# A two-block transformer layer in float32 halves: the first GEMM of the MLP in paired form, and pooling moved behind the attention

**Profiler page.** The page is one execution under the profiler, slowest core; times in us unless marked ns, Lnnn a source line. Parts: engine busy times, 40 slices in busy tenths (PEclk is TensorE's granted clock), DMA queues, the critical chain, the costliest instruction groups (busy, mean ns, idle before and its releaser), DMA issues.

```text
span 1716.4 us, 27560 instructions
## 1 busy us (share of the span) xinstructions
PE 1696.1 (99%) x10425; PEld 1507.0 (88%) x10425; DVE 1104.2 (64%) x1115; ACT 824.6 (48%) x1072; POOL 55.0 (3%) x53
## 2 busy tenths in 40 slices
PE   9999999999999999999999999999999999999998
PEld 6888888789998999889988998799989988888886
DVE  4544545555777677777777777765565566757654
ACT  6455554544444544454444444444434444444443
POOL 1000000000000000000000000000000001101100
PEclk9999999999999999999999999999999999999999
DMA  8642644466777777777777787656455656565662
GB/s 305 192 147 63 199 148 149 140 210 222 278 271 264 252 250 273 261 258 276 253 249 265 268 283 260 227 172 202 156 163 169 189 180 195 183 190 177 197 207 87
DMA packets 170689, 361.59 MB, mean 211 GB/s; under 512 B 10907, under 2 KB 15579, under 8 KB 170336
## 3 DMA queue, kind: packets, MB, share of 16 engines
q1 hardware_dynamic: 168272, 352.24, 61.9%
q0 software_dynamic: 2032, 7.56, 1.3%
q10 hardware_dynamic: 288, 0.39, 0.1%
HBM read 358.00 MB, written 2.15 MB: 210 GB/s over the span
## 4 chain that ended last, share of the span: by engine, by line
PE 83%; DVE 1%; issue 0%; DVEq 0%; POOL 0%; ACT 0%; ACTq 0%
PE G L636 32%; PE G L653 30%; PE S L667 5%; PE G L667 5%; PE G L670 3%; PE S L670 3%; PE S L653 3%; PE S L623 1%; PE G L642 1%; PE S L986 0%; PE S L979 0%; PE S L966 0%; PE S L940 0%; PE S L951 0%; PE S L955 0%
## 5 line engine op out<-in xcount | busy, mean ns | idle before, releaser
L1259 DVE TENSOR_TENSOR w_lo<-raw,w_hi 128x1024 fp32r<-128x1024 f32 (+2 forms) x576 | 708.1, 1245 | 467.6 <-ACT w_hi L1009 466.2
L1009 ACT ACTIVATE w_hi<-raw 128x1024 fp32r<-128x1024 f32 (+2 forms) x576 | 594.8, 1046 | 586.9 <-PE G L653 230.6
L653 PE MATMUL G<-w_hi,X_pair 128*128 128x512 f32 (+2 forms) x1984 | 607.7, 385 | 2.1 <-DVE w_lo L1259 1.3
L636 PE MATMUL G<-Y_pair,w_hi 128*128 128x256 f32 x3136 | 554.7, 280 | 0.0
L636 PEld LDWEIGHTS G<-Y_pair,w_hi 128*128 128x128 f32 x3136 | 478.4, 188 | 2.8 <-issue 1.9
L653 PEld LDWEIGHTS G<-w_hi,X_pair 128*128 128x128 f32 x1984 | 368.8, 188 | 79.3 <-issue 5.7
L636 PE MATMUL G<-Y_pair,w_lo 128*128 128x256 f32 x1568 | 437.1, 279 | 0.0
L653 PE MATMUL G<-w_lo,X_pair 128*128 128x512 f32 (+2 forms) x992 | 379.6, 383 | 0.0
L636 PEld LDWEIGHTS G<-Y_pair,w_lo 128*128 128x128 f32 x1568 | 294.8, 188 | 0.0
L653 PEld LDWEIGHTS G<-w_lo,X_pair 128*128 128x128 f32 x992 | 186.5, 188 | 35.6 <-issue 0.5
L1272 DVE SCALAR_TENSOR_TENSOR ada_acc<-ada_w,c_silu,ada_acc 128x768 f32<-128x768 f32 x120 | 121.3, 1011 | 0.0
(11 more groups left out here) (292 smaller groups left out, 1269.5 us busy)
## 6 DMA issues: line engine op xcount, KB each, us to landing
raw<-in_w_in SPq DMA_DIRECT2D x144, 512.0 KB, 4.4
raw<-in_w_mlp_in SPq DMA_DIRECT2D x128, 512.0 KB, 5.3
raw<-in_w_mlp_out SPq DMA_DIRECT2D x128, 512.0 KB, 6.5
ada_w<-in_w_ada SPq DMA_DIRECT2D x64, 768.0 KB, 4.8
raw<-in_w_out SPq DMA_DIRECT2D x64, 512.0 KB, 4.3
raw<-in_w_merge SPq DMA_DIRECT2D x64, 512.0 KB, 4.1
raw<-in_w_branch_attn SPq DMA_DIRECT2D x16, 512.0 KB, 4.3
raw<-in_w_branch_pool SPq DMA_DIRECT2D x16, 512.0 KB, 5.7
```

Of the source, the lines that this page charges most:

```text
L636: ins = nc.tensor.matmul(G[:, bank, j // 2, TOK * (j % 2):TOK * (j % 2 + 1)], w[:, s % SPLIT, c, cut], a[:, c0 + c, :], start=first and c ...
L653: ins = nc.tensor.matmul(token_bank(bank, tt)[:, 0:n], a[:, c0 + c, tok], w[:, s % SPLIT, c, 0:n], start=first and c == 0 and k == 0, stop ...
L1009: nc.scalar.activation(w_hi[:, s % SPLIT, :, 0:n], raw[:, k, :, 0:n], ACT.Copy).then_inc(hi_ready, 1)
L1259: nc.vector.tensor_tensor(w_lo[:, s % SPLIT, :, 0:n], raw[:, k, :, 0:n], w_hi[:, s % SPLIT, :, 0:n], ALU.subtract).then_inc(lo_ready, 1)
```

**Old kernel.**

| what | us |
|---|---|
| median of 3 runs (1718.21 to 1719.46) | 1718.66 |
| the profiled execution, its own time | 1718.24 |
| its span, first to last instruction | 1716.4 |
| TensorE busy | 1696.1 (99%) |
| TensorE weight loads busy | 1507.0 (88%) |
| VectorE busy | 1104.2 (64%) |
| ScalarE busy | 824.6 (48%) |
| the costliest group on VectorE, w_lo (line 1259), 576 times | 708.1 |

**Task.**

```python
def squared_relu_mlp(h, w1, w2):                 # w1: 2048 x 8192, w2: 8192 x 2048
    return jnp.square(jax.nn.relu(h @ w1)) @ w2
...
    x = x + token_mixing(h, ...)                 # block 1
    h = rmsnorm(x, norm_mlp[l])
    x = x + squared_relu_mlp(h, w_mlp_in[l], w_mlp_out[l])
...
    proj = h @ w_in                              # block 2, 2048 x 4608
    q, k, v, gate_a, u, gate_p = jnp.split(proj, SPLIT_POINTS, axis=-1)
    y_a = windowed_gqa(q, k, v, rel_table, sink) * jax.nn.silu(gate_a)
    y_p = multiscale_pool(u, w_pool_grp, pool_scale) * jax.nn.silu(gate_p)
    merged = g_a * (y_a @ w_br_attn) + g_p * (y_p @ w_br_pool)
```

**Modification.** Four things change.

1. The first GEMM of the MLP uses `gemm_pair`. Column blocks 0 and 2 go to the four banks of `S`, 1 and 3 to those of `G`. The second GEMM's blocks use `S` for the first two and `G` for the last two.
2. The stage `up{b}` copies the low-half sums with ScalarE (as many elements as the ReLU before), adds the high-half sums to them on VectorE, and squares with the ReLU in one VectorE operation: one VectorE operation more. It uses `x_nf` as its buffer.
3. Since `S` is in use earlier, the transposes of `res_T3` go to `G`, ScalarE's unused output of the squares in `down` goes to `hid`, and the `mod` stage uses the other banks of `G`.
4. In P3 all four `pool` pieces stand behind `win_V3` (slots 45, 46, 47, 49 for 42, 43, 45, 46), `pool_W` goes from slot 48 to slot 53 behind `ya0`, the last operation of a piece writes over `u`, and `w_grp` moves by 16 KB. Its load still waits for the stages ahead of `pool_0`.

```diff
 for _j in range(4):
-    stage("P2", 8 * _j + 7, f"up{_j}", A=1, D=1)
+    stage("P2", 8 * _j + 7, f"up{_j}", A=1, D=2)
...
-    if _g == 3:
-        stage("P3", 42, "pool_0", D=3)
     stage("P3", _s + 5, f"win_S{_g}", P=1, A=1, D=1)
-    if _g == 3:
-        stage("P3", 43, "pool_1", D=4)
     stage("P3", _s + 6, f"win_V{_g}", P=1, D=1)
-stage("P3", 45, "pool_2", D=5)
-stage("P3", 46, "pool_3", D=6)
+stage("P3", 45, "pool_0", D=3)
+stage("P3", 46, "pool_1", D=4)
+stage("P3", 47, "pool_2", D=5)
 stage("P3", 47, "inb5", A=1)
-stage("P3", 48, "pool_W", P=1, A=1, D=1)
+stage("P3", 49, "pool_3", D=6)
 stage("P3", 50, "ya0", A=1, D=2)
+stage("P3", 53, "pool_W", P=1, A=1, D=1)
...
-                    gemm(s, loop, slot, ("Y" if b < 4 else "X", SUB * p, (b + 1) % 2, NW, p == 0, p == 7), 4 if b < 4 else 0)
+                    if b < 4:
+                        gemm_pair(s, loop, slot, "Y", SUB * p, (S_BANKS, G_BANKS)[b % 2], p == 0, p == 7)
+                    else:
+                        gemm(s, loop, slot, ("X", SUB * p, O_BANK[b - 4], NW, p == 0, p == 7))
...
+                    if s == 0:
+                        pe.wait_ge(dve_side, step("D", "down1", 2, i - 1) if i else done("D", "res_T2"))
+                    if i == 0 and s in (6, 7):
+                        pe.wait_ge(dve_side, step("D", "res_T3", s - 5))
+                    if s == 8:
+                        pe.wait_ge(dve_side, step("D", "down3", 2, i - 1) if i else done("D", "res_T3"))
+                    if s in (16, 24, 32, 48):
+                        pe.wait_ge(dve_side, step("D", f"up{0 if s == 16 else 1 if s == 24 else 2 if s == 32 else 3}", 1, i))
...
-                    nc.scalar.activation(hid[:, :, :], G[:, (b + 1) % 2, :, :], ACT.Relu).then_inc(act_side, 1)
+                    nc.scalar.activation(right[:, :, :], halves_of((S, G)[b % 2], 1), ACT.Copy).then_inc(act_side, 1)
...
-                    nc.vector.tensor_tensor(hid[:, :, :], hid[:, :, :], hid[:, :, :], ALU.mult).then_inc(dve_side, 1)
+                    nc.vector.tensor_tensor(right[:, :, :], halves_of((S, G)[int(name[2:]) % 2], 0), right[:, :, :],
+                                            ALU.add).then_inc(dve_side, 1)
+                    dve.wait_ge(dve_side, step("D", name, 1, i))
+                    nc.vector.scalar_tensor_tensor(chunked(hid), right[:, :, :], 0.0, right[:, :, :],
+                                                   ALU.max, ALU.mult).then_inc(dve_side, 1)
...
-                        junk = S[:, 3, :] if k < 2 else src
+                        junk = hid[:, tt, :] if k < 2 else src
...
-                    nc.vector.scalar_tensor_tensor(pl_T[:, 2 * g:2 * g + 2, :], total, 1.0 / POOL_SIZES[g],
-                                                   here[:, :, PAD:PAD + TOK], ALU.mult, ALU.subtract).then_inc(dve_side, 1)
+                    mid = here[:, :, PAD:PAD + TOK]
+                    nc.vector.scalar_tensor_tensor(mid, total, 1.0 / POOL_SIZES[g], mid,
+                                                   ALU.mult, ALU.subtract).then_inc(dve_side, 1)
```

More of the change, by code:

```diff
@@ L434, in program @@
         probs2, at2 = put("probs2", at2, [P, 4, TOK])
-        w_grp, at3 = put("w_grp", X_AT, [P, 4, 2, PGW])
-        pl_T, at3 = put("pl_T", at3, [P, 8, TOK])
+        w_grp, _ = put("w_grp", X_AT + 16 * KB, [P, 4, 2, PGW])
         assert at2 <= X_AT + 32 * KB
@@ L468, in token_bank, with turn_bank @@
             return G[:, bank, tt, :] if bank < 2 else S[:, 2 * (bank - 2) + tt, :]
+        def turn_bank(name, k):
+            return G[:, 1, k, :] if name == "res_T3" else S[:, k % 4, :]
         S_BANKS = [S[:, k, :] for k in range(4)]
@@ L545, in chunked, with halves_of @@
             return tile[:, :, :].rearrange("p a (c q) -> p (a c) q", q=TOK)
+        right = x_nf[:, :, :].rearrange("p a (c q) -> p (a c) q", q=TOK)
+        def halves_of(four, k):
+            banks = S[:, :, :] if four is S else G[:, :, :, :].rearrange("p a b q -> p (a b) q")
+            return banks[:, :, TOK * k:TOK * (k + 1)]
         block = ctx.enter_context(nc.Block())
@@ L709, in loop_waits @@
                     b = s // 8
[L710 to L717, removed]
+                    if s == 0:
[6 more added lines that the diff above has]
+                        pe.wait_ge(dve_side, step("D", f"up{0 if s == 16 else 1 if s == 24 else 2 if s == 32 else 3}", 1, i))
                     if b == 4 and s % 2 == 0:
                         pe.wait_ge(dve_side, done("D", f"hid{(s % 8) // 2}", i))
-                    if b in (6, 7) and s % 8 == 0:
-                        pe.wait_ge(dve_side, step("D", f"down{b - 6}", 2, i))
                 else:
@@ L774, in turn_chunks @@
                         for tt in range(NT):
-                            ins = swap(S[:, k % 4, TOK * c + P * tt:TOK * c + P * (tt + 1)], f(tt))
+                            ins = swap(turn_bank(name, k)[:, TOK * c + P * tt:TOK * c + P * (tt + 1)], f(tt))
                     ins.then_inc(pe_side, 1)
@@ L814, in stages @@
                     pe.wait_ge(dve_side, step("D", "down2", 2, QUARTERS - 1))
-                    fold(G[:, 1, 0, 0:2 * KC], 0, 2 * KC)
+                    fold(G[:, 0, 0, 0:2 * KC], 0, 2 * KC)
                     for _ in range(WARM_UP[2]):
-                        nc.tensor.matmul(G[:, 1, 1, :], mats[:, C_ONES, :], norm_f[:, 0:NW], start=True, stop=True)
+                        nc.tensor.matmul(G[:, 0, 1, :], mats[:, C_ONES, :], norm_f[:, 0:NW], start=True, stop=True)
                     return
@@ L987, in stages @@
                                                    w_grp[:, k // 2, c, P * (k % 2):P * (k % 2 + 1)],
-                                                   pl_T[:, 2 * (k // 2) + c, :], start=c == 0, stop=c == 1)
+                                                   u[:, 2 * (k // 2) + c, PAD:PAD + TOK], start=c == 0, stop=c == 1)
                     ins.then_inc(pe_side, 1)
@@ L1020, in halves @@
                         act.wait_ge(used, OUT_AT - len(ALL) + c // SUB + 1)
-                    src = S[:, k % 4, :].rearrange("p (c q) -> p c q", c=2)
+                    src = turn_bank(name, k).rearrange("p (c q) -> p c q", c=2)
                     if gain is None:
@@ L1335, in stages @@
                     dve.wait_ge(pe_side, done("P", name))
-                    nc.vector.tensor_copy(ada_v[:, 0, :], G[:, 1, 0, 0:KC])
-                    nc.vector.scalar_tensor_tensor(ada_v[:, 1, :], G[:, 1, 0, KC:2 * KC], 1.0, pre_g[:, :],
+                    nc.vector.tensor_copy(ada_v[:, 0, :], G[:, 0, 0, 0:KC])
+                    nc.vector.scalar_tensor_tensor(ada_v[:, 1, :], G[:, 0, 0, KC:2 * KC], 1.0, pre_g[:, :],
                                                    ALU.add, ALU.mult).then_inc(dve_side, 1)
@@ L1504, in stages @@
                     for tt in range(NT):
-                        nc.vector.scalar_tensor_tensor(x[:, tt, c], G[:, (n + 1) % 2, tt, :], stat[:, 44 + tt:45 + tt],
+                        nc.vector.scalar_tensor_tensor(x[:, tt, c], token_bank(O_BANK[n], tt), stat[:, 44 + tt:45 + tt],
                                                        x[:, tt, c], ALU.mult, ALU.add).then_inc(dve_side, 1)
```

1 line of the change is left out of this document (added).

**Outcome.** New time over old: 0.9975, so close to no change.

| what | us |
|---|---|
| changed kernel, median of 11 runs (1712.43 to 1714.76) | 1713.89 |
| kernel before on the same chip, median of 11 runs (1716.81 to 1719.46) | 1717.44 |
| ratio, 95% interval | 0.9975 (0.9967 to 0.9983) |
| profiled execution of the changed kernel, its own time | 1713.45 |
| its span | 1711.6 |

What follows compares the result with a forecast made beforehand. TensorE was taken as the bound, busy 1696.1 of 1716.4 us. 3.4 us from the first GEMM and 1.3 from P3 made 4.7, taking the median of 1718.66 to 1714.0, range 1712.4 to 1716.3.

Steps and rivals of the forecast that it cites:

- First GEMM, 3.4 us: MLP's first GEMM in P2: 1024 sets at 346.7 ns instead of 350.0, the pace read from P4; 3.4 us less.
- The rival that the columns alone set the pace: First GEMM in P2: both forms move 768 columns, so no gain there; time 1717.4, chance 0.05.
- Stage `up` at nothing: MLP's stage up: the added VectorE operation, 1.3 us, lies beside TensorE with 3.6 us spare; cost nothing.
- Each us is paid 16 times: Stage up in the MLP: if the cover went, each us would be paid 16 times.
- the rival with VectorE behind: w_lo behind each `up` in the MLP: 1 us past the spare loses 16 us, time 1730; chance 0.04.
- Banks: New waits of TensorE from the changed banks: on work mostly at least a block old, so cost nothing.
- `win_V3`, 1.1 us: P3, attention ahead of pooling: without the wait for `pool_1`, `win_V3` ends at 1269.48 for 1270.60; 1.1 us gained.
- `pool_W`, 0.3 us: P3, ahead of `pool_W`: 1.26 us of wait become 1.0, 0.2 at sub 53 and 0.8 for `ya0`; 0.3 us gained.
- a rival had allowed 1.6 either way: Seam of P2 and P3: the half-clock stretch may shift, time 1712.4 or 1715.6; chance of the second 0.06.
- The sum of 4.7 us: Whole kernel: 3.4 us from the first GEMM plus 1.3 from P3, 4.7 us less.

Runs made afterwards that it cites:

- run 3: Changed kernel with each 512-column matmul of the MLP's first GEMM split into two of 256 columns with the same weights; 1716.72 us, ratio 0.9994.
- four copies: Changed kernel with four extra copies of the new VectorE operation in each of the 16 up stages; 1745.53 us.
- three copies: Changed kernel with three extra copies of the new VectorE operation in each of the 16 up stages; 1726.03 us.
- run 4: Changed kernel with `pool_W` one slot later, 54 for 53; 1714.20 us, ratio 0.9978.
- run 1: Changed kernel with the stages of P3 at their old slots, so the paired first GEMM alone; 1714.61 us, ratio 0.9980.
- run 2: Kernel before with only the new order of the P3 stages, the pieces written over `u` and `w_grp` moved; 1716.41 us, ratio 0.9990.

**Why the prediction was right, and where its terms were off.**

- **First GEMM, 3.4 us.** Right to the hundredth: P2 fell by 3.40 us, and 346.7 ns is the pace of a set. Taking the row of the same code in P4 was what made it so. The rival that the columns alone set the pace fell in run 3: same columns, 254 sets for 256. By the formula in the Trainium skill, "TensorE: Matmul & The Clock Gate", section "Back-to-back issue gap", the estimate for this part was 2.6 us; the trace shows 3.40.
- **Stage `up` at nothing.** Right. The new operation took 1.22 us for 1.3, and 3.46 us were spare for 3.6. "Each us is paid 16 times" is what three to four copies show (1.26 us a place for one operation). The price of the rival with VectorE behind, 16 us for 1 us past the edge, was too low: three copies, 0.3 us past it, already cost 12.65. VectorE is at 75% of the stretch (66.65 of 88.60 us), for 77% forecast, because the fourth `up` of a turn falls in the second GEMM.
- **Banks.** No new wait of TensorE shows in P2. Right.
- **`win_V3`, 1.1 us.** The wait is gone. From `win_S3` on, `win_V3` starts 1.07 us earlier and ends 1.15 us earlier. Its four matmuls take 1.88 us, not the 1.72 that the term took.
- **`pool_W`, 0.3 us.** The two waits were forecast as 0.2 and 0.8 us and came as 0.2 and 0.66, at the places and by the operations named. `inb5` and sub 51 held nothing, sub 51 with 0.2 us to spare and not 0.4. Five subs of 2.80 us added to the old 14.52 us from `win_V3` to `pool_W` make 28.52; it took 28.20, which is the 0.3. The rows of the waits fell by more, from 1.26 to 0.86 us, but the term had charged nothing for starting again at sub 53: sub 52 and the wait behind it take 3.16 us from start to start, 0.36 more than a sub without a wait, for 0.2 us in the row. And `win_V3` to P4 as a whole grew by 0.16 us, because the 18 subs behind `pool_W` ran at 353.3 ns a set and not at 350.0: 18 x 8 x 3.3 ns = 0.48 us. In the third run of the same kernel they ran at 350.0, and the stretch was 85.61, 0.3 under before; with `win_V3` that makes 1.37 us, against 1.3 in the sum. So the step was sound, and P3 gave 0.9 in place of 1.3 us in the first trace for a pace that the sum did not know to vary.
- **What the sum left out.** The seam behind the MLP gave 0.34 us, for which a rival had allowed 1.6 either way. It is the execution's and not the change's: in run 4, with the same MLP, the seam takes 9.83 us, for 9.76 before. P5 takes 0.33 us longer in every kernel with the paired form in the MLP (95.84 in run 1, against 95.51 in run 2 and 95.52 in run 3). No engine computes longer: from P5's first matmul to the end of the last VectorE operation it is 92.76 us in both traces. All of the 0.33 lies behind that, where SyncE waits for the last output transfers to land. SyncE's own waits show it, first of the kernel before, then of the changed one:

```profile
SPq L343 <- DMA out<-o_sb: 2.0, 1, 2.0
```

```profile
SPq L341 <- DMA out<-o_sb: 2.4, 1, 2.4
```

  Run 3 has the buffers and stages of the changed kernel and waits 2.0 us, so these are not the reason; what is, stays open. The seam and P5 cancel in the total.
- **The total.** The sum of 4.7 us stood against 4.8 between the profiled executions, of which 0.4 is the time ahead of the MLP. That differs between executions anyway: 405.09, 405.14 and 407.27 us for the changed kernel. So the mechanism carries 4.3 us of it (3.40 and 0.91), and the close hit owes something to small errors that cancel. The hit of the median, 1713.89 for 1714.0, owes more to luck. The forecast took 4.7 us off 1718.66, a median of three; over eleven the kernel before has 1717.44, and the medians moved by 3.6 us.

**What to carry to other kernels.**

Price a changed form of an inner loop by another stretch of the same kernel that runs that form already, and check the price by splitting the form back with all else in place. Work that is added under the cover of a lead is free up to an edge that can be read in one subtraction (when the late operand ends, when it is wanted), but past the edge it is paid at every place and with a restart on top, so stay a full operation away from it. A long step of the bound engine is itself a cover: put it where the longest foreign chain would otherwise show (`pool_W` over `ya0`), not behind that chain.

**What was unexpected of the hardware.**

- **Sets of three 256-column matmuls come at one of two paces,** 350.0 or 353.3 ns, for whole stretches, at granted clock 1.00, and the same stretch of the same kernel shows either in different executions. It is 1% of TensorE's time there. Within a stretch of P3 that only such sets fill, the pace held from its first set to its last in all thirteen traces; it was another one only behind a wait or other matmuls of TensorE. The chain of the kernel before has both, five subs each:

```profile
1177.97 14.00 PE G L636 x120
```

```profile
1201.90 14.15 PE G L636 x120
```

  What decides which pace comes stays open.
- **A half-clock stretch cost little, and came and went.** Behind 2.04 us of waiting at the end of the MLP, the granted clock was 0.50 (1.2 GHz) for 3.3 us before, and 1.00 (2.4 GHz) after. The 16 small matmuls took 3.53 us at the lower level and 2.14 at the higher:

```profile
1114.89 2.14 PE L631 MATMUL S<-mats,y_n 128*128 128x128 f32 x16 [2.04 <-DVE y_n L1357]
...
1117.99 0.50 PE L644 MATMUL G<-Y_pair,w_hi 128*128 128x256 f32 x2 [0.97 <-DVE Y_pair L1368]
```

  But TensorE then waits 0.97 us for VectorE's `Y_pair`, where before its matmuls followed without a gap, so only 0.34 us arrive at the end. The changed kernel itself showed both: in its second run on another chip the 16 took 3.29 us behind the same wait.

```profile
1114.84 3.29 PE L631 MATMUL S<-mats,y_n 128*128 128x128 f32 x16 [2.04 <-DVE y_n L1357]
```

- **The same low stretch can fall elsewhere, and costs more there.** In the third trace of the changed kernel the granted clock is 1.00 at the seam and 0.50 (1.2 GHz) for 3.4 us in P1, with TensorE busy throughout:

```profile
188.20:191.60 3.40, 3.40 (x16) 0.50 0.67 216
```

  In the first trace of that kernel it is 1.00 (2.4 GHz) in the same window. From start to start TensorE loses 1.5 us to it, and it is most of why the MLP begins at 407.27 us and not at 405.14. Differences of 1 to 2 us between executions of one kernel can come from such a stretch alone, and so the halves of this change were told apart by stretches of the traces and not by medians.
